# A recurrence pipelined over sixteen units: its state products gathered in one group, its query transposes put ahead of the other blocks

## The chip, the cores and the metric
The kernel runs on one core of a Trainium2 chip. The metric is the device time of one execution, in microseconds (us). The engines are TensorE (PE in the profile's rows, PEld for its weight loads), VectorE (DVE), ScalarE (ACT), GpSimd (POOL) and SyncE (SP). Each runs its own list of instructions in order, and they wait for each other on semaphores.

## The reference, cut to what matters
Two transformer blocks in fp32 on 256 tokens of width 1024. The change lies in the second block's second layer, where an RWKV-style recurrence runs over 256 context and 256 image tokens, for 16 heads of 64 and in two directions:
```
def step(s, inp):
    r_t, w_t, k_t, v_t, a_t, b_t = inp
    sa = jnp.einsum('bhvk,bhk->bhv', s, a_t)
    s = s * w_t[:, :, None, :] + sa[..., None] * b_t[:, :, None, :] + v_t[..., None] * k_t[:, :, None, :]
    return s, jnp.einsum('bhvk,bhk->bhv', s, r_t)
```
`w` and `a` come from low-rank products (`tanh(xw @ w1) @ w2` and the like), `k_d` is `k` scaled by `a`, and the output adds a bonus `sum(r * k_d * r_k) * v` and is normed, gated and projected.

## The kernel before
`rwkv_scan` does the recurrence in chunks of 64 tokens, so that it becomes matmuls. One unit is a pair of heads in one direction: 16 units (`units`), eight chunks each. The work of a unit is spread over five turns of one software pipeline. In turn `s` of the loop, unit `g = s` gets its logits, decays and keys, `f = s-1` is transposed and scored, `l = s-2` has its triangular system inverted, `b = s-3` builds and steps its state, and `e = s-4` finishes its output. The order on each engine is written out by hand, and nothing is planned at run time.

On TensorE, and by the line numbers of the profile, the helpers are: `logits` (L2843, 8 matmuls) and `sums` (L2853, L2856) of g; `turn` (L2872, three groups of four transposes), `scores_ab` (L2882) with the transposes of the queries at its end (L2887), and `scores_kr` (L2904) of f; `lak_values` (L2913), `z` (L2927) and `dx` (L2935) of l, the last two five times each; `gw` (L2948), `mt` (L2957), `kv` (L2965, L2969), `ht` (L2983), `y_inside` (L2993, L2997) and `step` (L3007, six times) of b; `y_state` (L3013, four times), which adds what the states s = 4 to 7 give to a unit's output. Most matmuls work on a 64x64 quarter of the array, four of them side by side; `y_state` uses 128 rows and 64 columns, and the transposes and `sums` the whole array. An fp32 matmul stands in the trace as two, so that a `z` of 16 matmuls shows as x32; transposes stand once.

On VectorE: `add_offsets` (L3120, L3122), `masks` (L3128, L3130), `begin_x` (L3137), `place` (L3147), `turn_x` (three stream transposes, L3158 to L3160), `keys` (L3169, and L3172 for the directions), `exclude` (L3177), `decay_a` (L3181), `decay_r` (L3189), `sum_bonus` (L3194, L3198), `save_ht` (L3203), `save_mt` (L3207), `save_y` (L3216, L3219). On ScalarE: `copy` (L3329, all the moves out of PSUM but those of `gw`), `tanhs` (L3333, L3335), `decays` (L3344, L3345, L3347), `exclusive_decay` (L3354), `state` (L3367, L3371), and the three copies of `gw` (L3408 to L3410).

An inversion level n is a ring over three engines: `z(n)` on TensorE, `save_z` on ScalarE, `dx(n)` on TensorE, which also needs `turn_x(n)`, then `place(n)` on VectorE, and from there `z(n+1)`. Banks and buffers tie the units together: `F` (three PSUM banks) holds in turn the logits, the sums, the transposed blocks and the scores; `AT` and `BT`, into which ScalarE copies the transposed blocks of f, lie on `th_w` and `th_a`, which g still reads. So the copies wait:
```
if f < units - 1:
    act.wait_ge(sums_excl.sem, f + 2)
copy(AT, self.psum[:, F[0], :], turned_a, f + 1, a_saved)
if f < units - 1:
    act.wait_ge(b_ready.sem, f + 2)
copy(BT, self.psum[:, F[1], :], turned_b, f + 1, b_saved)
```
`begin_x(f)` waits for the copy `Lab` (of `scored_ab`) on ScalarE, and `scores_kr(f)` waits for `begin_x(f)`, since it overwrites what that reads.

Of the kernel before, what the change touches and what calls it, by code (L numbers as in the profile page):

```python
# [186 lines left out]
class Program:  # L187
# [2523 lines left out]
    def rwkv_scan(self, values, save_values, values_saved):  # L2711
# [116 lines left out]
        def _(pe):  # L2828
# [30 lines left out]
            def turn(u, b):  # L2859
                if b == 0:  # L2860
                    pe.wait_ge(rt_ready.sem, u + 1)
# [5 lines left out]
                elif b == 2 and u < units - 1:  # L2867
                    pe.wait_ge(sums_excl.sem, u + 2)
# [4 lines left out]
                last.then_inc(*done.up())  # L2873

            def scores_ab(u):
# [9 lines left out]
                pe.wait_ge(k_saved.sem, u + 1)  # L2885
                for t in range(2):
                    last = pe.transpose(self.psum[:, F[2], cols(t)], rt[:, cols(t)], ident[:, :])  # L2887
                last.then_inc(*turned_r.up())

            def scores_kr(u):  # L2890
                d = u % 2
                pe.wait_ge(x_begun.sem, u + 1)
                pe.wait_ge(r_saved.sem, u + 1)
# [13 lines left out]
            def lak_values(u):  # L2907
                i = u // 2
                pe.wait_ge(lak_masked.sem, u + 1)
                pe.wait_ge(r_saved.sem, u + 1)  # L2910
# [123 lines left out]
            values(pe, 3, 1)  # L3034
            for n in range(3):
                turn(0, n)
# [4 lines left out]
            for s in range(2, units + 4):  # L3041
# [5 lines left out]
                if e is not None:  # L3047
                    y_state(e, 6)
# [6 lines left out]
                if b is not None:  # L3055
                    mt(b)
                if e is not None:
                    y_state(e, 7)
                if l is not None:
                    dx(l, 2)  # L3060
                if g is not None:
                    logits(g)
                if s == units + 2:
                    output_gates()
                if b is not None:
                    kv(b)
                    ht(b, 0)
                if l is not None:
                    z(l, 3)
                if b is not None:  # L3070
                    ht(b, 1)
# [4 lines left out]
                if b is not None:  # L3076
                    step(b, 1)
                    y_inside(b)
# [4 lines left out]
                if f is not None:  # L3083
                    turn(f, 0)
                    turn(f, 1)
# [8 lines left out]
                if b is not None:  # L3094
                    step(b, 4)
                    y_state(b, 4)
# [4 lines left out]
                if b is not None:  # L3101
                    step(b, 5)
                    y_state(b, 5)
# [6 lines left out]
        def _(dve):  # L3110
# [5 lines left out]
            def add_offsets(u):  # L3116
# [4 lines left out]
                dve.wait_ge(a_logits.sem, u + 1)  # L3121
                dve.tensor_tensor(tiles(th_a), bank4(F[1]), row(i, 2 + d, 4), ALU.add).then_inc(*a_added.up())  # L3122
# [39 lines left out]
            def keys(u):  # L3162
                dve.wait_ge(a_tanh.sem, u + 1)
                dve.wait_ge(t1_ready.sem, u // 2 + 1)
                if u:
# [4 lines left out]
                    .then_inc(*kd_ready.up())  # L3170
                dve.wait_ge(nk_ready.sem, u // 2 + 1)
# [93 lines left out]
            for s in range(units + 4):  # L3265
# [3 lines left out]
                if l is not None:  # L3269
                    place(l, 1)  # L3270
                    turn_x(l, 2)
# [635 lines left out]
```

## Time and profile before
| what | value |
|---|---|
| median of 3 runs | 2922.47 us (2920.13 to 2925.99) |
| span of the profiled execution, first to last instruction | 2917.6 us |
| the same execution beside the median | its span ends 4.9 us under the median; what lies around the span is in the runs' times and not in the trace |
| PE busy | 2663.8 us, 91% of the span |
| DVE busy / ACT busy / POOL busy | 1366.9 (47%) / 983.7 (34%) / 189.3 us (6%) |
| mean granted TensorE clock | 0.964 of full speed |
| the recurrence in the trace | from about 2041 to 2410 us of the span |

A busy PE is not a PE at its peak: a matmul of a 64x64 tile stands with some 0.22 us from start to end while a new one starts every 0.02 us. So the distance from one group's start to the next one's start tells what a group costs, and busy time doesn't. "Idle before" names what released the engine; "issue" means that the profile shows nothing that it waited for.

### The profile page before, as it was taken

The numbers are of one execution on the slowest core, as the hardware profiler recorded it, in microseconds if no ns is written. First come the engines' busy times: TensorE is split into PE (matmuls) and PEld (weight loads), VectorE is DVE, ScalarE is ACT, GpSimd is POOL, SyncE is SP. The second block draws the span as 40 slices with busy tenths as digits, with TensorE's granted clock in tenths as the row PEclk, the third lists the DMA queues.
The fourth block names the chain that finished last, engine by engine and source line by source line (L and its number), as shares of the span: only waits on it lengthen the run. The fifth ranks groups of instructions, "written<-read, shape, count | busy, mean of one in ns | idle before, by whom it ended". The sixth has DMA issues, their size and how long they took to land.

```text
span 2917.6 us, 56415 instructions
## 1 busy us (share of the span) xinstructions
PE 2663.8 (91%) x24182; PEld 1779.7 (61%) x24182; DVE 1366.9 (47%) x1878; ACT 983.7 (34%) x1705; POOL 189.3 (6%) x195
## 2 busy tenths in 40 slices
PE   8999999999999999999999998899999989766666
PEld 6877877878878878875433333344778865332222
DVE  5776566877866567643100001423777773000001
ACT  4435655444446555531200100202555542000000
POOL 0102000000002000000000000002333310000000
PEclk9999999999999999999999999999999999987787
DMA  8764335776763347642899999822100017999997
GB/s 304 274 258 161 127 131 210 302 267 244 297 236 135 125 166 286 229 176 107 346 421 421 421 421 421 328 81 101 42 11 17 11 47 282 421 421 421 421 419 323
DMA packets 103997, 716.99 MB, mean 246 GB/s; under 512 B 11949, under 2 KB 14381, under 8 KB 19801
## 3 DMA queue, kind: packets, MB, share of 16 engines
q1 hardware_dynamic: 93016, 663.75, 57.8%
q10 hardware_dynamic: 10752, 49.81, 4.5%
q8 instruction: 191, 3.13, 0.4%
q14 instruction: 38, 0.30, 0.0%
HBM read 711.65 MB, written 1.86 MB: 245 GB/s over the span
## 4 chain that ended last, share of the span: by engine, by line
PE 61%; DMA 20%; DVE 10%; ACT 6%; issue 2%; SPq 0%; ACTq 0%; DVEq 0%
DMA weight_ring<-in_stream 20%; PE banks L2130 9%; PE banks L667 7%; PE banks L669 6%; PE banks L668 6%; PE banks L1960 3%; PE banks L2495 3%; PE banks L1103 3%; PE banks L1105 2%; PE banks L1104 2%; PE banks L2539 2%; ACT front L1371 2%; PE banks L1263 1%; PE banks L2935 1%; PE banks L2021 1%
## 5 line engine op out<-in xcount | busy, mean ns | idle before, releaser
L2130 PE MATMUL banks<-weight_ring,scratch 128*32 128x256 f32 (+1 forms) x4256 | 560.3, 507 | 148.6 <-DMA weight_ring<-in_stream 147.0
L2130 PEld LDWEIGHTS banks<-weight_ring,scratch 128*32 128x32 f32 (+1 forms) x4256 | 183.1, 129 | 505.9 <-DMA weight_ring<-in_stream 258.7
L664 DVE TENSOR_TENSOR split_high<-weight_ring,split_high 128x1024 fp32r<-128x1024 f32 x198 | 242.5, 1238 | 124.0 <-ACT split_high L659 121.8
L659 ACT CAST split_high<-weight_ring 128x1024 fp32r<-128x1024 f32 x198 | 206.8, 1052 | 272.8 <-PE banks L669 199.3
L2281 DVE TENSOR_TENSOR scratch<-scratch,banks 128x512 f32<-128x512 f32 (+1 forms) x32 | 17.8, 555 | 561.5 <-PE banks L2130 561.5
L1463 DVE TENSOR_TENSOR split_high<-weight_ring,split_high 128x1024 fp32r<-128x1024 f32 x128 | 160.2, 1262 | 160.9 <-ACT split_high L1356 160.8
L667 PE MATMUL banks<-split_high,features_low 128*128 128x512 f32 x480 | 189.9, 396 | 0.2 <-DVE resid L700 0.2
L669 PE MATMUL banks<-split_high,features_high 128*128 128x512 f32 x480 | 187.1, 390 | 0.0
L668 PE MATMUL banks<-split_high,features_high 128*128 128x512 f32 x480 | 186.8, 389 | 0.0
L1356 ACT CAST split_high<-weight_ring 128x1024 fp32r<-128x1024 f32 x128 | 133.0, 1049 | 150.1 <-PE banks L1105 144.2
L2190 ACT ACTIVATE scratch<-banks 128x512 f32<-128x512 f32 (+1 forms) x32 | 15.7, 491 | 477.7 <-PE banks L2130 477.7
L1103 PE MATMUL banks<-split_high,features_low 128*128 128x512 f32 x392 | 156.5, 399 | 0.3
L1105 PE MATMUL banks<-split_high,features_high 128*128 128x512 f32 x392 | 152.9, 390 | 0.0
L1104 PE MATMUL banks<-split_high,features_high 128*128 128x512 f32 x392 | 152.9, 390 | 0.0
L2192 ACT COPY scratch<-banks 128x512 f32<-128x512 f32 (+1 forms) x32 | 15.3, 479 | 329.5 <-PE banks L2103 329.5
L2289 DVE TENSOR_TENSOR scratch<-banks,scratch 128x512 f32<-128x512 f32 (+1 forms) x32 | 17.9, 558 | 192.4 <-PE banks L2130 192.4
L667 PE MATMUL banks<-split_high,scratch 128*128 128x512 f32 x264 | 103.7, 393 | 1.2 <-DVE resid L700 1.2
L669 PE MATMUL banks<-split_high,scratch 128*128 128x512 f32 x264 | 102.8, 389 | 0.0
L668 PE MATMUL banks<-split_high,scratch 128*128 128x512 f32 x264 | 102.7, 389 | 0.0
L667 PEld LDWEIGHTS banks<-split_high,features_low 128*128 128x128 f32 x480 | 90.1, 188 | 19.5 <-DVE resid L700 0.6
L668 PEld LDWEIGHTS banks<-split_high,features_high 128*128 128x128 f32 x480 | 90.2, 188 | 19.0
L669 PEld LDWEIGHTS banks<-split_high,features_high 128*128 128x128 f32 x480 | 90.1, 188 | 19.0
(448 smaller groups left out, 4870.2 us busy)
## 6 DMA issues: line engine op xcount, KB each, us to landing
weight_ring<-in_stream SPq DMA_DIRECT2D x628, 1024.0 KB, 9.8
scratch<-in_kept ACTq DMA_DIRECT2D x24, 1024.0 KB, 7.6
scratch<-in_pair_rows ACTq DMA_DIRECT2D x8, 448.0 KB, 3.7
scratch<-in_kept ACTq DMA_DIRECT2D x6, 512.0 KB, 5.5
scratch<-in_lora ACTq DMA_DIRECT2D x2, 1536.0 KB, 9.3
front<-in_gain_rows ACTq DMA_DIRECT2D x5, 512.0 KB, 3.7
bias<-bias_rows SPq DMA_DIRECT2D x1, 2304.0 KB
scratch<-in_routing ACTq DMA_DIRECT2D x1, 1040.5 KB, 4.9
```

The source lines that it names most:

```text
L659: act.copy(split[i % 4][0], source(i)).then_inc(*self.rounded.up())
L664: dve.tensor_tensor(lo, source(i), hi.bitcast(F32), ALU.subtract).then_inc(*self.rest.up())
L667: pe.matmul(out, lhs_lo, hi, start=start, stop=False)
L668: pe.matmul(out, lhs_hi, lo, start=False, stop=False)
L669: return pe.matmul(out, lhs_hi, hi, start=False, stop=stop)
L1103: pe.matmul(out, lhs_lo, hi, start=start, stop=False)
L1104: pe.matmul(out, lhs_hi, lo, start=False, stop=False)
L1105: return pe.matmul(out, lhs_hi, hi, start=False, stop=stop)
L1356: act.copy(split[i % 3][0], source(i)).then_inc(*self.rounded.up())
L1463: dve.tensor_tensor(lo, source(i), hi.bitcast(F32), ALU.subtract).then_inc(*self.rest.up())
L1960: last = pe.matmul(self.psum[:, 2 * t + half, :], lhs(k, t), w[:, j * D + half * NB:j * D + (half + 1) * NB], start=(k == 0), stop=(k == K ...
L2130: last = pe.matmul(self.psum[q * M:(q + 1) * M, (GATE, UP, DOWN)[part], 0:W], left, w[j][:, q * W:(q + 1) * W], start=(k == 0), stop=(k == ...
```

## The change
On TensorE the four `y_state` of a unit, before spread over two turns (4 and 5 of b, 6 and 7 of e), become one group of e between `z(l, 2)` and `logits(g)`. The two query transposes leave the end of `scores_ab` and become `turn_queries`, ahead of `turn(f, 0)`, with the waits that this needs. `dx(l, 2)` and `mt(b)` go behind `logits(g)`, both `ht` behind `dx(l, 3)`, and `y_inside` from behind the first `step` to behind the fifth. On VectorE `sum_bonus` goes to the head of the next turn, `add_offsets` ahead of `place(l, 2)`, `save_ht` and `exclude` between `place(l, 3)` and `turn_x(l, 4)`, and `keys` is cut in two: the keys ahead of `place(l, 3)`, the `directions` behind `turn_x(l, 4)`. `decay_r` moves up to before `begin_x`. On ScalarE `decays` goes ahead of `state(b, 0)`, its last part becomes `chunk_decays` behind it, `save_r` goes ahead of the copies into `AT` and `BT`, and `exclusive_decay` from before `save_z(l, 5)` to behind `state(b, 4)`. No operation is added or left out.

The diff, cut to its core:
```
                 elif b == 2:
+                    pe.wait_ge(r_saved.sem, u + 1)
...
+            def turn_queries(u):
+                pe.wait_ge(rt_ready.sem, u + 1)
+                if u < units - 1:
+                    pe.wait_ge(sums_excl.sem, u + 2)
+                else:
+                    pe.wait_ge(lakv_saved.sem, u)
+                for t in range(2):
+                    last = pe.transpose(self.psum[:, F[2], cols(t)], rt[:, cols(t)], ident[:, :])
+                last.then_inc(*turned_r.up())
...
@@ TensorE, turn s of the loop @@
-                if e is not None:
-                    y_state(e, 6)
                 if b is not None:
                     gw(b)
                 if l is not None:
                     dx(l, 1)
                     lak_values(l)
                     z(l, 2)
-                if b is not None:
-                    mt(b)
                 if e is not None:
-                    y_state(e, 7)
-                if l is not None:
-                    dx(l, 2)
+                    for n in range(4, 8):
+                        y_state(e, n)
                 if g is not None:
                     logits(g)
                 if s == units + 2:
                     output_gates()
+                if l is not None:
+                    dx(l, 2)
                 if b is not None:
+                    mt(b)
                     kv(b)
-                    ht(b, 0)
                 if l is not None:
                     z(l, 3)
-                if b is not None:
-                    ht(b, 1)
                 if g is not None:
                     sums(g)
                 if l is not None:
                     dx(l, 3)
                 if b is not None:
+                    ht(b, 0)
+                    ht(b, 1)
                     step(b, 1)
-                    y_inside(b)
                 if l is not None:
                     z(l, 4)
                 if b is not None:
                     step(b, 2)
                 if f is not None:
+                    turn_queries(f)
                     turn(f, 0)
                     turn(f, 1)
...
                     step(b, 4)
-                    y_state(b, 4)
                 if f is not None:
                     scores_ab(f)
                 if l is not None:
                     dx(l, 5)
                 if b is not None:
                     step(b, 5)
-                    y_state(b, 5)
+                    y_inside(b)
                 if f is not None:
                     scores_kr(f)
@@ VectorE, turn s, as it stands after @@
    masks(l), place(l, 1), turn_x(l, 2), sum_bonus(f), save_y(e), add_offsets(g), place(l, 2), turn_x(l, 3),
    save_mt(b), keys(g), place(l, 3), save_ht(b), exclude(g), turn_x(l, 4), directions(g), place(l, 4),
    turn_x(l, 5), decay_r(g), begin_x(f), place(l, 5), turn_x(f, 1), decay_a(g)
@@ ScalarE, turn s @@
+                if g is not None:
+                    decays(g)
                 if b is not None:
                     state(b, 0)
                 if g is not None:
-                    decays(g)
+                    chunk_decays(g)
...
                 if f is not None:
+                    save_r(f)
...
-                if g is not None:
-                    exclusive_decay(g)
                 if l is not None:
                     save_z(l, 5)
                 if b is not None:
                     state(b, 4)
+                if g is not None:
+                    exclusive_decay(g)
                 if f is not None:
                     copy(Lab[f % 2], ...)
-                    save_r(f)
```

## Rows read from the trace of the kernel before

**Rows 1.** The page's head: span and number of instructions.
```profile
span 2917.6 us, 56415 instructions
```
**Rows 2.** Timeline of DVE, `begin_x` alone: start, duration, and idle before it.
```profile
2041.64 0.73 DVE L3137 COPY_PREDICATED scratch<-scratch,banks 128x512 f32<-128x512 uint32 x1 [12.41 <-ACT scratch L3329]
...
2065.72 0.74 DVE L3137 COPY_PREDICATED scratch<-scratch,banks 128x512 f32<-128x512 uint32 x1 [2.96 <-ACT scratch L3329]
...
2369.67 0.73 DVE L3137 COPY_PREDICATED scratch<-scratch,banks 128x512 f32<-128x512 uint32 x1 [2.41 <-ACT scratch L3329]
```
**Rows 3.** Timeline of PE over the second half of one turn.
```profile
2210.54 0.67 PE L2935 MATMUL banks<-scratch 64*64 64x32 f32 x32
2211.02 0.31 PE L3007 MATMUL banks<-scratch 64*64 64x64 f32 x4
2211.17 0.40 PE L2993 MATMUL banks<-scratch 64*64 64x64 f32 x8
...
2212.78 1.09 PE L2872 MATMUL banks<-ident,scratch 128*128 128x128 f32 x8
2213.80 0.67 PE L2935 MATMUL banks<-scratch 64*64 64x32 f32 x32
...
2215.61 0.31 PE L3007 MATMUL banks<-scratch 64*64 64x64 f32 x4
2215.85 0.43 PE L3013 MATMUL banks<-scratch 128*64 128x128 f32 x2
2216.21 1.33 PE L2882 MATMUL banks<-scratch 64*64 64x64 f32 x64
2217.47 0.44 PE L2887 MATMUL banks<-ident,scratch 128*128 128x128 f32 x2
2217.84 0.67 PE L2935 MATMUL banks<-scratch 64*64 64x32 f32 x32
...
2219.07 1.13 PE L2904 MATMUL banks<-scratch 64*64 64x128 f32 x48
...
2220.05 0.25 PE L2927 MATMUL banks<-scratch 64*64 64x32 f32 x2
```
**Rows 4.** Timeline of PE: three of its pauses, all in the first half of a turn.
```profile
2179.13 1.15 PE L2913 MATMUL banks<-scratch 64*64 64x64 f32 x32 [0.36 <-DVE scratch L3128]
...
2201.89 0.86 PE L2913 MATMUL banks<-scratch 64*64 64x64 f32 x22 [0.57 <-issue]
...
2205.87 0.94 PE L2843 MATMUL banks<-scratch 64*128 64x128 f32 x11 [0.65 <-issue]
```
**Rows 5.** DMA queues, 2100 to 2300 us: packets, MB, share.
```profile
q8 instruction: 51, 0.84, 1.7%
```
**Rows 6.** Groups by line and form, 2100 to 2300 us, DVE: busy, mean ns, idle.
```profile
L3147 DVE COPY_PREDICATED scratch<-scratch,banks 128x128 f32<-128x128 uint32 x92 | 24.7, 326 | 15.5 <-PE banks L2935 15.4
...
L3158 DVE STREAM_TRANSPOSE scratch<-scratch 128x256 f32<-128x256 f32 x37 | 16.4, 443 | 1.0
...
L3177 DVE TENSOR_TENSOR scratch<-banks,scratch 128x512 f32<-128x512 f32 x9 | 6.2, 692 | 0.3
```
**Rows 7.** The same view, ACT.
```profile
L3329 ACT COPY scratch<-banks 128x512 f32<-128x512 f32 x45 | 25.5, 587 | 8.0 <-DVE scratch L3177 4.8 <-PE banks L2913 2.3 <-PE banks L2882 0.5
...
L3371 ACT ACTIVATE scratch<-banks,small 64x64 f32<-64x64 f32 x72 | 22.3, 310 | 11.5 <-PE banks L3007 10.6
L3329 ACT COPY scratch<-banks 128x256 f32<-128x256 f32 x55 | 20.2, 368 | 11.5 <-PE banks L2927 11.2
...
L3354 ACT ACTIVATE scratch<-scratch 128x512 f32<-128x512 f32 x9 | 6.5, 722 | 0.2
```
**Rows 8.** Timeline of PE and of DVE in the last unit's turn.
```profile
2393.53 0.69 PE L2957 MATMUL banks<-scratch 64*64 64x64 f32 x32 [1.88 <-ACT scratch L3410]
...
2401.09 0.69 DVE L3207 TENSOR_TENSOR scratch<-banks,scratch 128x512 f32<-128x512 f32 x1 [2.19 <-PE banks L2969]
```
**Rows 9.** Windows: PE, PEld, DVE, ACT, POOL busy, granted clock, DMA.
```profile
2100.00:2150.00 50.00, 47.69 (x1620) 41.05 (x1620) 38.87 (x93) 29.62 (x76) 20.64 (x19) 1.00 0.07 23
...
2394.00:2398.00 4.00, 4.00 (x23) 1.82 (x16) 3.90 (x8) 3.12 (x5) 0.00 (x0) 0.57 0.02 4
```

More of the change, by code:

```diff
@@ L2873, in turn, with turn_queries @@
                 last.then_inc(*done.up())
+            def turn_queries(u):
+                pe.wait_ge(rt_ready.sem, u + 1)
+                if u < units - 1:
+                    pe.wait_ge(sums_excl.sem, u + 2)
+                else:
+                    pe.wait_ge(lakv_saved.sem, u)
+                for t in range(2):
+                    last = pe.transpose(self.psum[:, F[2], cols(t)], rt[:, cols(t)], ident[:, :])
+                last.then_inc(*turned_r.up())
             def scores_ab(u):
@@ L3054, in _ @@
                     z(l, 2)
-                if b is not None:
-                    mt(b)
                 if e is not None:
-                    y_state(e, 7)
-                if l is not None:
-                    dx(l, 2)
+                    for n in range(4, 8):
+                        y_state(e, n)
                 if g is not None:
@@ L3268, in _ @@
                     masks(l)
-                if l is not None:
                     place(l, 1)
                     turn_x(l, 2)
+                if f is not None:
+                    sum_bonus(f)
                 if e is not None:
                     save_y(e)
+                if g is not None:
+                    add_offsets(g)
                 if l is not None:
@@ L3276, in _ @@
                     turn_x(l, 3)
-                if g is not None:
-                    add_offsets(g)
                 if s == units + 2:
@@ L3284, in _ @@
                     save_mt(b)
+                if g is not None:
+                    keys(g)
+                if l is not None:
+                    place(l, 3)
+                if b is not None:
                     save_ht(b)
@@ L3302, in _ @@
                     turn_x(l, 5)
+                if g is not None:
+                    decay_r(g)
                 if f is not None:
@@ L3313, in _ @@
                     decay_a(g)
-                if g is not None:
-                    decay_r(g)
-                    sum_bonus(g)
         @self.block.scalar
@@ L3436, in _ @@
                     save_z(l, 3)
+                if g is not None:
+                    decays(g)
                 if b is not None:
@@ L3459, in _ @@
                     copy(KT, self.psum[:, F[2], :], turned_k, f + 1, k_saved)
-                if g is not None:
-                    exclusive_decay(g)
                 if l is not None:
@@ L3465, in _ @@
                     state(b, 4)
+                if g is not None:
+                    exclusive_decay(g)
                 if f is not None:
```

44 lines of the change are left out of this document (22 added, 22 removed).

## The prediction
> **What bounds the kernel now.** I read the page for the span, then the windows, then the timelines of single engines over whole turns, and the chain of waits last. The recurrence is 13% of the span [rows 1], and only it changes. Its sixteen `begin_x` mark its turns. From the second to the last they stand 14 turns apart, (2369.67 - 2065.72) / 14 = 21.71 us each; the first turn takes 24.08 [rows 2]. TensorE is busy 47.69 of 50 us there at full clock [rows 9], so it looks like the bound. But its groups, counted from start to start, show where a turn really goes.
>
> I cut a turn at `dx(l, 3)`, 2210.54. From there to `scores_kr` at 2219.07 are 8.53 us, and to the next turn's `z(l, 1)` at 2220.05 another 0.98 [rows 3]. This half is 9.51 us with next to no pause. The half from `z(l, 1)` to `dx(l, 3)` is the rest, 21.71 - 9.51 = 12.2 us, and here the pauses lie. One is a wait of `lak_values` for `masks` (0.36 us of visible idle). Others have no releaser: 0.57 us inside `lak_values` and 0.65 inside `logits`, in the middle of groups [rows 4]. Their resumptions are 3.98 us apart. The instruction queue brings 51 packets in 200 us, one per 3.92 us, 0.84 MB or 16 KB each [rows 5], and TensorE takes 1620 matmuls and 1620 loads per 50 us [rows 9], which are 254 instructions in 3.92 us. So one packet is one block of some 256 instructions, and a pause of this kind is TensorE at the end of a block whose successor hasn't come. TensorE lives close to the pace of its own instructions.
>
> [...]
>
> **The change part by part.**
>
> *State products.* An isolated `y_state` starts 0.24 us after the `step` before it and holds its successor back 0.36 us, where a `step` before 64x64 work takes 0.15 (2211.02 to 2211.17): it costs 0.24 + 0.36 - 0.15 = 0.45 us, four of them 1.80. The nearest row of a group of eight instructions on the whole array is the two `turn`s, 1.02 us from 2212.78 to 2213.80 [rows 3]. With the same entry, 1.02 + 0.24 - 0.15 = 1.11 us. The group saves 0.69 us a turn. Two of the four leave the half before `dx(l, 3)` with 0.90 and four come in with 1.11: that half gets +0.21, the other -0.90.
>
> [...]
>
> *Query transposes.* Alone they take 0.37 us [rows 3] and a switch; ahead of `turn` they are two more of a row, 2/8 of 1.02 = 0.26. I count -0.2 in the second half.
>
> *Both `ht`* move across the cut. No row has them alone. They are 16 instructions on half of the quarters; between `step` and `step` 32 instructions of `dx` take 0.48 [rows 3], and I take 0.42, at least 0.24. The first half gets -0.42, the second +0.42.
>
> *`masks`* no longer stands behind `decay_r` and `sum_bonus`. That removes `lak_values`' wait: 0.36 us visible every second turn, about twice that from start to start (a stall is seen only after the last matmul has ended), so -0.35 a turn. `add_offsets` ahead of `place(l, 2)` lets `sums` start without a wait for the tanh, -0.1.
>
> First half: +0.21 - 0.42 - 0.35 - 0.1 = -0.66, to 11.54 us. `mt`, `dx(l, 2)` and `logits` change places at no cost, as long as `place(l, 2)` ends under `mt` and `kv`: VectorE is free after `add_offsets`, about 1.3 us after the logits, and `dx`, `mt`, `kv` after them take over 2.
>
> Second half, by TensorE alone: 8.53 - 0.90 - 0.2 + 0.42 = 7.85 us to `scores_kr`. But here the other engines set the end. `scores_kr` needs `begin_x`, that `Lab`, and in front of `Lab` now stands one unbroken chain, in us after `dx(l, 3)` starts:
> - `dx` ends and is seen: 0.73; `place(l, 3)` twice 0.25: 1.23; `save_ht` 0.33: 1.56; `exclude` 0.61: 2.17; `turn_x` three transposes of 0.46: 3.55; `directions` to its end 0.69: 4.27 [rows 6]. Only then may ScalarE copy `BT`.
> - ScalarE: `BT` 0.59, `state(3)` two of 0.31 and a gap, 0.66, `KT` 0.61, `save_z` 0.34, `state(4)` 0.66, `exclusive_decay` 0.63, `Lab` 0.59 [rows 7]. Together 4.08: 8.35.
> - `begin_x` 0.73 and its semaphores [rows 2]: 9.18.
>
> Inputs of these steps come earlier: `scored_ab` at about 7.1, `turned_k` at 5.2. So `scores_kr` starts at 9.18, not 7.85: TensorE waits there for over a us, in place of a turn's 8.53 before. The half grows by 0.65. This is where the stall goes that the shorter list of TensorE makes. `turn_queries`, which waits for `exclude` (2.17 + 0.13), and `dx(l, 4)`, behind `turn_x`, wait a little too, under this cover. Behind `scores_kr` stand `step(b, 6)` and the next `z`.
>
> So far -0.66 + 0.65 = 0. What is left is the block fetch. While TensorE waits a us before `scores_kr`, its next block arrives, and the pause at the next boundary is less. Of pauses of 0.57 and 0.65 in a turn [rows 4] I give back 0.25; the bounds are 0 and 0.6. Steady turns: 14 x -0.25 = -3.5 us.
>
> *The ends.* In the last unit's turn `mt` waited 1.88 us for the copies of `gw`; now the state products and `output_gates` stand before it and fill this wait. VectorE waited 2.19 us in `save_mt` for `kv` [rows 8], so up to 2.2 us can come back; the gates also ran at a granted clock of 0.57 right behind that idle time [rows 9] and may run at full clock without it. I take -2.2 (bounds 0 and -2.2). The first turn, 2.37 us longer than the later ones, has `sums` waiting for the tanh; ordered ahead, it gives 0.6 (bounds +1 and -2.4).
>
> Sum: -3.5 - 2.2 - 0.6 = -6.3 us. The span of 2917.6 becomes 2911.3, the same 4.9 us lie around it as between span and median, and the median of 2922.47 becomes 2916.2.
>
> POOL and the queues: `decay_b` waits for `directions`, some 4 us later than now, and is needed in the next turn only. The one DMA in the recurrence, the pair rows, stays behind the decays.
>
> **The rivals.**
> - *TensorE gets all it is relieved of.* [...] Against it: the chain consists of measured durations. It decides from where `Lab` starts within 0.2 us after `scores_ab`. Chance 0.2.
> - *Slower: the fetch paces the first half.* If that half is as long as its blocks take to come, its -0.66 isn't realized, while the +0.65 of the chain is. Half of that loss is 14 x +0.4 = +5.6, with the ends at their worst 2929; with the ends as taken 2925.5. For it: two boundaries in a row with pauses, 3.98 us apart. Against it: the wait before `scores_kr` is itself time to fetch. It decides once the fetch leaves under 0.3 of the 0.66. Chance 0.19.
> - *It cancels.* The two halves balance at zero and nothing comes back from the fetch; only the ends gain: 2919.7. Chance 0.26.
> - My forecast, -6.3: 0.35.
>
> **How the numbers follow.** No change is within 0.2%, 5.8 us, which is about what runs that spread over 5.9 us can tell. The forecast's own range, 2912 to 2920, lies on both sides of 2916.6, more on the faster side: 0.25 and 0.1. With the first rival: faster 0.45. With the third: same 0.36. Slower 0.19. The range takes in the first rival with its ends and half of the second: 2907 to 2926.
>
> **What would show it.** In the trace after: one group of x8 at L3013 between `z` and `logits`, 1.1 us from start to start; no wait of L2913 for L3128; L3137's start 8.4 us after `dx(l, 3)` (before: 7.75), ScalarE without a gap from `BT` to `Lab`; an idle time of TensorE before L2904 of 0.5 us or more, released by L3137; the turn at 21.45. The prediction is wrong if L3137 follows `scores_ab` at once, if the pauses in the first half grow, or if the last turn's `mt` still waits.

## The result, and the profile after
The changed kernel takes 2930.29 us (median of 11 runs, 2925.77 to 2932.34), the kernel before 2922.32 us beside it (11 runs): a ratio of 1.0033, 95% interval 1.0024 to 1.0043. It is slower by a third of a percent, and the prediction said faster by a fifth. The profiled execution's span grew from 2917.6 [rows 1] to 2930.5 us, 12.9 us, more than the 8 us between the medians.

The page's head of the changed kernel:
```profile
span 2930.5 us, 56446 instructions
## 1 busy us (share of the span) xinstructions
PE 2659.7 (91%) x24182; PEld 1788.7 (61%) x24182; DVE 1366.3 (47%) x1878; ACT 988.1 (34%) x1705; POOL 182.9 (6%) x195
```
The same matmuls, copies and vector operations; TensorE is even busy 4 us less. `begin_x` again marks the turns (it is L3142 here). Timeline of DVE, that line alone:
```profile
2041.86 0.73 DVE L3142 COPY_PREDICATED scratch<-scratch,banks 128x512 f32<-128x512 uint32 x1 [5.99 <-ACT scratch L3340]
...
2062.89 0.72 DVE L3142 COPY_PREDICATED scratch<-scratch,banks 128x512 f32<-128x512 uint32 x1 [1.08 <-ACT scratch L3340]
...
2384.47 0.73 DVE L3142 COPY_PREDICATED scratch<-scratch,banks 128x512 f32<-128x512 uint32 x1 [1.52 <-ACT scratch L3340]
```
Against [rows 2], the first turn takes 21.03 us (24.08 before), the other fourteen (2384.47 - 2062.89) / 14 = 22.97 us each (21.71), and what follows the last `begin_x` is 1.9 us shorter (2930.5 - 2384.47 against 2917.6 - 2369.67). So -3.0 + 14 x 1.26 - 1.9, and 0.2 ahead of the recurrence: +12.9. All of the loss lies in the steady turns, 1.26 us each.

Where in a turn? Timeline of PE over most of one turn of the changed kernel. L2933 is `z`, L2941 `dx`, L3019 `y_state`, L2881 the query transposes, L2871 `turn`, L2891 `scores_ab`, L2910 `scores_kr`, L2954 `gw`:
```profile
2189.33 0.67 PE L2933 MATMUL banks<-scratch 64*64 64x32 f32 x32 [1.65 <-issue]
...
2191.77 0.67 PE L2941 MATMUL banks<-scratch 64*64 64x32 f32 x32
...
2194.42 0.41 PE L2881 MATMUL banks<-ident,scratch 128*128 128x128 f32 x2 [0.36 <-DVE scratch L3184]
2194.67 1.04 PE L2871 MATMUL banks<-ident,scratch 128*128 128x128 f32 x8
...
2199.14 0.62 PE L2891 MATMUL banks<-scratch 64*64 64x64 f32 x26 [0.78 <-issue]
...
2202.72 0.46 PE L2910 MATMUL banks<-scratch 64*64 64x64 f32 x16 [0.56 <-issue]
...
2204.11 1.10 PE L2954 MATMUL banks<-scratch 64*64 64x128 f32 x32 [0.37 <-ACT scratch L3384]
...
2207.49 0.66 PE L3019 MATMUL banks<-scratch 128*64 128x128 f32 x8
2208.08 1.16 PE L2843 MATMUL banks<-scratch 64*128 64x128 f32 x16
```
The group of `y_state` is there, and from its start to `logits` it takes 0.59 us, half of what I had reckoned. But TensorE now pauses without a releaser for 1.65, 0.78 and 0.56 us, three boundaries of instruction blocks in less than one turn. That they are boundaries can be counted in the trace, over TensorE's loads, matmuls and semaphore instructions in order of start. There are 48,980 (24,182 loads, 24,182 matmuls, 616 others), and the instruction queue brings 191 packets of 16 KB: 48,980 / 191 = 256.4 per packet. Of the 35 gaps over 0.55 us between two starts from 2070 to 2370 us, 32 end at the 194th instruction or a multiple of 256 behind it; before, 14 of 20. In each of the sixteen traces this place is the commonest end of such gaps, from 10 of 38 (e5) to 36 of 36 (e3), where no other has more than two. e2, below, has 1024 TensorE instructions more than the kernel before and 195 packets instead of 191; e1 has 1008 fewer than the changed kernel and 187. So a packet is a block of 256 instructions here.

That a pause at a boundary is a wait for the packet shows in the packets' times. Over the sixteen traces, from 2070 to 2370 us, 1167 blocks have one fetch starting in them. At the 405 of them with a gap of more than 0.4 us at their end, TensorE goes on 2.15 to 2.98 us after the start of that fetch, and of the 762 others only one ends sooner than 2.14 us after it. The view of waits over 2070 to 2370 us sums the pauses up (us in total, times, longest). The kernel before:
```profile
PE banks L2913 <- DVE scratch L3128: 4.3, 6, 1.1
PE banks L2927 <- issue: 4.1, 7, 1.3
PE banks L2904 <- DVE scratch L3137: 1.6, 7, 0.2
PE banks L2935 <- issue: 1.6, 4, 0.7
PE banks L2957 <- issue: 1.5, 3, 0.6
```
and the changed one:
```profile
PE banks L2933 <- issue: 9.4, 9, 1.6
PE banks L2881 <- DVE scratch L3184: 4.7, 13, 0.4
PE banks L2954 <- ACT scratch L3384: 3.6, 10, 0.4
PE banks L2891 <- issue: 3.4, 4, 0.9
PE banks L3013 <- issue: 2.6, 2, 1.6
PE banks L2941 <- issue: 2.6, 5, 0.8
...
PE banks L2910 <- DVE scratch L3142: 2.1, 4, 0.7
```
The wait of `lak_values` for `masks` (L2913 for L3128) is gone, as predicted. In its place stand new waits of `turn_queries` (in all 13 turns) and `gw` (ten times), 0.36 us each, and the pauses without a releaser have more than doubled: all "issue" rows of the view come to 11.1 us before and 28.5 after. The last line is `scores_kr` waiting for `begin_x`: not over a us in every turn, but 2.1 us in four turns. Of the instruction queue, 49 packets come in the 200 us from 2100 instead of 51 [rows 5].

By the prediction's own cut, mean of 13 turns by their starts in the two traces: the half from `z(l, 1)` to `dx(l, 3)` went from 12.16 to 11.77 us, and the half from `dx(l, 3)` to the next `z(l, 1)` from 9.67 to 11.28. So the loss lies in the second half. In the four turns where nothing disturbs that half it is 10.32, against 9.51 before; block pauses and the clock add the rest. I call a gap of more than 0.4 us between two starts at a block boundary a block gap. Over the 13 turns they sum to 12.1 us in the first halves and 1.9 in the second before, and to 21.3 and 15.3 after.

The second thing that is new is the granted clock. Before, it stayed at 1.00 from 2067 us to the end of the steady turns. After, it fell to 0.50 five times in the steady turns, and rose again each time. One of these stretches, and the stretch behind it (windows: PE, PEld, DVE, ACT, POOL busy, granted clock, DMA):
```profile
2125.00:2128.40 3.40, 3.13 (x42) 2.83 (x44) 2.04 (x5) 1.81 (x5) 1.59 (x2) 0.52 0.02 5
2130.00:2133.00 3.00, 2.56 (x136) 2.42 (x129) 1.15 (x3) 2.86 (x8) 0.30 (x1) 1.00 0.02 5
```
and what TensorE did there:
```profile
2125.27 0.66 PE L2881 MATMUL banks<-ident,scratch 128*128 128x128 f32 x2 [0.36 <-DVE scratch L3184]
2125.72 1.91 PE L2871 MATMUL banks<-ident,scratch 128*128 128x128 f32 x8
```
The eight transposes take 1.84 us from start to start instead of 1.01. Four of the five falls came right behind the new wait ahead of `turn_queries`. The fifth, at 2374.3 us and twice as long, came behind a pause at a block boundary:
```profile
2373.76 0.32 PE L2933 MATMUL banks<-scratch 64*64 64x32 f32 x8 [1.95 <-issue]
```
In the second profile of the same kernel (e12, below) only one of five falls stands at that wait; each of the other four came within 3 us behind a pause of 1.5 to 1.7 us without a releaser. Nine of the fourteen steady turns hold no fall, and their mean is 22.68 us. By this comparison the clock explains 22.97 - 22.68 = 0.3 us of a turn's 1.26, and the other 1 us lies at full clock.

### The profile page after: what moved, and what is told of

The parts are those of the page before. It is cut to its first block, busy times and chain, and to the rows that moved or that the text cites. A ratio compares the mean times of both kernels' runs of the same rounds, so it can differ in the third digit from the quotient of the medians.

```text
span 2930.5 us, 56446 instructions
## 1 busy us (share of the span) xinstructions
PE 2659.7 (91%) x24182; PEld 1788.7 (61%) x24182; DVE 1366.3 (47%) x1878; ACT 988.1 (34%) x1705; POOL 182.9 (6%) x195
## 4 chain that ended last, share of the span: by engine, by line
PE 63%; DMA 20%; DVE 9%; ACT 5%; issue 3%; SPq 0%; ACTq 0%; DVEq 0%
DMA weight_ring<-in_stream 20%; PE banks L2130 8%; PE banks L667 6%; PE banks L669 6%; PE banks L668 6%; PE banks L2495 3%; PE banks L1960 3%; PE banks L1103 3%; PE banks L1105 2%; PE banks L1104 2%; PE banks L2539 2%; ACT front L1371 2%; PE banks L2941 1%; PE banks L1263 1%; PE banks L2933 1%
## 5 line engine op out<-in xcount | busy, mean ns | idle before, releaser
L2192 ACT COPY scratch<-banks 128x512 f32<-128x512 f32 (+1 forms) x32 | 15.3, 479 | 333.8 <-PE banks L2103 333.8
L3340 ACT COPY scratch<-banks 128x256 f32<-128x256 f32 (+1 forms) x176 | 80.5, 470 | 74.1 <-PE banks L2933 40.7
L668 PEld LDWEIGHTS banks<-split_high,features_high 128*128 128x128 f32 x480 | 90.2, 188 | 19.0
```

What stands on the lines that cost most here:

```text
L668: pe.matmul(out, lhs_hi, lo, start=False, stop=False)
```

## The experiments
Two theories stood at the start. A: the turn is set by work and waits, above all by the chain over VectorE and ScalarE that the prediction added up. B: the turn is set by the arrival of instruction blocks. Later C (the granted clock) and D (two limits of one length) came in. Each experiment ran beside the kernel before on its chip, and ratios are to that. A turn's length comes from one profiled execution: the changed kernel's two profiles have steady turns of 22.97 and 22.73 us, and 22.68 and 22.27 without a fall of the clock (e12). Differences of that size between two profiles say little.

**Less for TensorE under a wait (e1).** `y_inside` left out of the changed kernel:
```
                     step(b, 5)
-                    y_inside(b)
+                    pe.wait_ge(ht_saved.sem, b + 1)
```


> The changed kernel with y_inside left out (its 64 TensorE instructions a turn are not issued, so the output lacks the part of a unit's own chunks). Where it stood, TensorE waits for begin_x anyway. Theory A, the chain over VectorE and ScalarE sets the turn: nothing comes back, 2930 within 3 us. Theory B, the arrival of instruction blocks sets it: a quarter of a block of 256 less is a quarter of 3.8 us, 0.95 us a turn, 14 us over 15 turns: 2916.


Measured: 2933.75 us, ratio 1.0032 (1.0018 to 1.0046), the same as the changed kernel. By the time alone this is theory A. The trace says something else. First and last steady `begin_x`, and the window over the steady turns:
```profile
2062.44 0.72 DVE L3142 COPY_PREDICATED scratch<-scratch,banks 128x512 f32<-128x512 uint32 x1 [1.02 <-ACT scratch L3340]
...
2383.52 0.73 DVE L3142 COPY_PREDICATED scratch<-scratch,banks 128x512 f32<-128x512 uint32 x1 [1.74 <-ACT scratch L3340]
```
```profile
2070.00:2370.00 300.00, 254.50 (x8801) 225.29 (x8794) 217.49 (x512) 169.08 (x403) 94.85 (x95) 0.94 0.04 12
```
A steady turn is 22.93 us, as in the changed kernel, but the clock is 0.94 in this window (0.98 in the changed kernel's): it fell for 2.9 us of a turn. The seven turns without a fall have a mean of 21.79, which is 0.89 less than the 22.68 of the changed kernel and 0.48 less than the 22.27 of its second profile. Theory B had said 0.95 for 64 instructions. So a gain of B's kind stands in the turns without a fall, and the others lost it again, by the clock (theory C) or by the idle times of 0.9 to 1.8 us that stand ahead of six of the eight falls; this run doesn't part the two.

**More instructions, hardly more work (e2)**, on the kernel before, at the head of the third `z`:
```
+                if n == 3:
+                    filler()
...
+            def filler():
+                for t in range(4):
+                    for g, c in quads:
+                        pe.matmul(self.psum[half(g ^ c), LB + g, 256 + 2 * t:258 + 2 * t], ident[half(c), 0:HD], ident[half(c), 0:2],
+                                  start=True, stop=True)
```


> The kernel before with 16 small matmuls more a turn (64 more TensorE instructions, 64x64 by 2 columns, into unused columns, at the head of the third z). Theory A, TensorE's own work and the engines around it set the turn: at most the 0.28 us that 16 matmuls of dx or half a z take, 4 us in all: 2926. Theory B, block arrival: 0.95 us a turn, 14 us: 2936.


Measured: 2941.31 us, ratio 1.0062 (1.0049 to 1.0075), 19.7 us over the kernel before. That is more than either theory said and far from A's 4. (A's price was set too low: in the trace the filler's starts take 0.50 us, so A should have said 7.)
```profile
2064.82 0.73 DVE L3145 COPY_PREDICATED scratch<-scratch,banks 128x512 f32<-128x512 uint32 x1 [2.96 <-ACT scratch L3337]
...
2389.36 0.74 DVE L3145 COPY_PREDICATED scratch<-scratch,banks 128x512 f32<-128x512 uint32 x1 [2.01 <-ACT scratch L3337]
```
The steady turn is 23.18 us; the nine turns without a fall of the clock have a mean of 22.76, 1.06 over the kernel before. 64 instructions that do next to nothing cost 1 us where their own starts take 0.50. This is the clearest evidence for B.

**The chain made shorter (e3)** in the changed kernel: `directions(g)` back behind `keys(g)`, `exclusive_decay(g)` behind the copy `Lab`:
```
                     keys(g)
+                    directions(g)
...
-                if g is not None:
-                    directions(g)
...
-                if g is not None:
-                    exclusive_decay(g)
...
                          scored_ab, f + 1, lab_saved)
+                if g is not None:
+                    exclusive_decay(g)
```

> The changed kernel with directions back behind keys, ahead of place(l, 3), and exclusive_decay behind the copy Lab: the chain from dx(l, 3) to Lab gets 0.7 + 0.6 us shorter and Lab follows scores_ab at once. Theory A: the 0.74 us a turn between scores_ab and begin_x that the change added comes back, 10 us: 2920. Theory B: blocks still arrive every 3.8 us, so less than half of it does: 2925 to 2930, unless the granted clock no longer falls in the recurrence (4 falls of 3.4 us cost some 6 us).


Measured: 2933.23 us, ratio 1.0035 (1.0026 to 1.0044): nothing came back, A's 2920 is missed by 13 us. The turns without a fall are 22.57 instead of 22.68. `begin_x` did come sooner, 8.35 us after `dx(l, 3)` in the mean instead of 9.05, so the chain got shorter; but the turn kept its length. The chain alone wasn't what bounded it.

**The grouping alone (e4)**, on the kernel before:
```
-                if e is not None:
-                    y_state(e, 6)
...
-                    y_state(e, 7)
+                    for n in range(4, 8):
+                        y_state(e, n)
...
-                    y_state(b, 4)
...
-                    y_state(b, 5)
```


> The kernel before with one part of the change: the four y_state of unit e in one group, where y_state(e, 7) stood. Three isolated groups go, 0.69 us of TensorE a turn. Theory A, TensorE's work sets the turn: 10 us faster, 2912. Theory B, block arrival: the number of instructions is the same, so nothing, 2922 within 4 us.


Measured: 2923.90 us, ratio 1.0010 (1.0001 to 1.0020). The 10 us of theory A are not there; if anything it is 0.1% slower. Its `begin_x` comes 7.8 us after `dx(l, 3)` as before, though `scores_ab` now starts 0.6 us sooner: in this half the chain was the limit before the change too. And the first half grew by 0.4 us, though it got less work. The block gaps of both halves sum to 21.2 us over 13 turns, 14.0 before: time that was saved stands there as pauses.

**`y_inside` back (e5)** in its old place, in the changed kernel:
```
                     step(b, 1)
+                    y_inside(b)
...
                     step(b, 5)
-                    y_inside(b)
```

> The changed kernel with y_inside back behind the first step, between sums and the transposes, its place before the change. Theory B2: a turn costs the sum over its blocks of 256 TensorE instructions of the larger of what the block takes to execute and some 3.8 us to fetch; the change put sums, the waits for exclude and turn_x and the transposes into one block of 5 to 6 us, and y_inside's 64 fast instructions in between shorten it by up to 0.8 us a turn, of which half is seen: 2924. Theory A (the wait before scores_kr sets the turn): the 0.83 us then lie ahead of the transposes, nothing gained, 2930 or a little more.


Measured: 2926.83 us, where the kernel before has 2918.22 on that chip: 1.0039 (1.0024 to 1.0055). A miss for the expected gain. Its profiled execution, 2921.7 us of span, is a low one. In it TensorE stands 1.45 us a turn before `scores_kr`, waiting for `begin_x`:
```profile
PE banks L2910 <- DVE scratch L3142: 18.9, 13, 1.6
```
This is the wait that the prediction had put into the changed kernel. And the block gaps of the second halves are nearly gone: 1.6 us (2 gaps) over 13 turns, where the changed kernel has 15.3 us (14). One kind of standing still has taken the place of the other.

**`y_inside` late (e6)**, alone, on the kernel before (with the wait for `ht_saved` that `y_state(b, 4)` then needs):
```
                     step(b, 1)
-                    y_inside(b)
...
                     step(b, 4)
+                    pe.wait_ge(ht_saved.sem, b + 1)
                     y_state(b, 4)
...
                     step(b, 5)
+                    y_inside(b)
                     y_state(b, 5)
```

> The kernel before with y_inside alone moved behind the fifth step. Theory B2: the slow instructions, sums and transposes, come closer together, and the turn gets 0.3 to 0.5 us longer: 2928. Theory A: the same work in another place, 2922 within 3 us.


Measured: 2927.96 against 2918.22, ratio 1.0042 (1.0028 to 1.0055), as much as the whole change costs. The time fits B2, but the trace suggests a plainer cause. In it `begin_x` keeps its place, and `y_inside` stands behind it:
```profile
2218.35 0.40 PE L2997 MATMUL banks<-scratch 64*64 64x64 f32 x8
2218.68 0.43 PE L3013 MATMUL banks<-scratch 128*64 128x128 f32 x2
2219.04 1.13 PE L2904 MATMUL banks<-scratch 64*64 64x128 f32 x48
```
From `begin_x` to `scores_kr` it is 1.6 us instead of 0.8. Behind the first `step` its 0.83 us had lain under the time that `place(l, 3)` takes, where TensorE would have waited; behind the fifth it lies on the path. No run parts this from B2, but the block gaps of both halves hardly grew, 14.0 us before and 16.4 here.

**The wait filled (e7).** e1 again, with two matmuls in place of `y_inside`:
```
+            def filler():
+                for h in range(2):
+                    pe.matmul(self.psum[half(1), Y, 0:SEQ], Sbd[half(0), 0, half(1)], self.lora2[half(0), 0, 0:SEQ], start=False, stop=False,
+                              skip_group_check=True)
...
-                    y_inside(b)
+                    pe.wait_ge(ht_saved.sem, b + 1)
+                    if b < units - 1:
+                        filler()
```


> The changed kernel with y_inside left out, as in the first experiment, and in its place two matmuls of 64x64 by 256 columns (8 instructions, about 0.86 us of TensorE, a zero stationary operand added to the output bank, so that they change nothing) under the wait before scores_kr. Theory C, the granted clock falls because TensorE stands idle in this kernel, and without y_inside it fell in 2.9 us of a turn instead of 1.5: with the wait filled it falls less, the 0.9 us a turn that the blocks give back are kept, and the time is 2920. Without theory C it is the 2934 of the first experiment.


Measured: 2911.68 us, ratio 0.9987 (0.9977 to 0.9997). It does more than e1, 0.86 us of TensorE a turn, and is faster: e1 is 12.1 us over the kernel before beside it, this one 6.5 under. Its `begin_x` and its window:
```profile
2065.30 0.72 DVE L3149 COPY_PREDICATED scratch<-scratch,banks 128x512 f32<-128x512 uint32 x1 [1.05 <-ACT scratch L3347]
...
2363.90 0.73 DVE L3149 COPY_PREDICATED scratch<-scratch,banks 128x512 f32<-128x512 uint32 x1 [1.53 <-ACT scratch L3347]
```
```profile
2070.00:2370.00 300.00, 267.25 (x9576) 232.57 (x9571) 232.01 (x549) 179.00 (x430) 95.03 (x95) 0.99 0.04 12
```
The turn is 21.33 us. The clock is 0.99 instead of 0.94, and the turns without a fall are 21.22. That the fillers keep the clock up is what C had said. But the pauses without a releaser fell too, from 31.8 us in e1 to 14.6 here, and the turns without a fall got 0.57 us shorter, which isn't the clock's. How much of the gain is the clock's is not shown.

**The ends alone (e8)**, on the kernel before: `add_offsets(g)` earlier in turn s = 2, and `output_gates` ahead of `mt(b)` in the last unit's turn:
```
-                if b is not None:
+                if b is not None and s < units + 2:
                     mt(b)
...
                     output_gates()
+                    mt(b)
...
                     save_y(e)
+                if s == 2:
+                    add_offsets(g)
...
-                if g is not None:
+                if g is not None and s != 2:
                     add_offsets(g)
```

> The kernel before with what the change did at its two ends alone: in the loop's first turn (s = 2) add_offsets ahead of place(l, 2), in the last unit's turn output_gates ahead of mt. The middle turns are untouched. The changed kernel's profile has the first turn 3.0 us shorter and everything behind the last begin_x 1.9 us shorter; if these belong to the two orders, this kernel is 4 to 5 us faster than the one before: 2917.


Measured: 2917.80 against 2918.22, ratio 1.0000 (0.9990 to 1.0009). A miss. Its profile has the first turn at 26.6 us, longer than before, and everything behind the last `begin_x` 5 us shorter. So the 3.0 us at the first turn don't come from that order alone, and what these two ends give together can't be told from nothing.

**Chain short and `y_inside` back together (e9):** the diffs of e3 and e5 in one kernel.

> The changed kernel with both undone that each alone gave nothing: the chain is short (directions behind keys, exclusive_decay behind Lab) and y_inside stands behind the first step. Theory D, two limits of nearly the same length: with y_inside back the turn waits for the chain (TensorE stood 1.45 us a turn before scores_kr), with the chain short it waits for blocks; only both together shorten it. Steady turn 21.7 us or less, 0 to 6 us faster than the kernel before. Against it: if the grouping and the transposes ahead cost by themselves, it stays 0.2 to 0.3% slower than before.


Measured: 2925.91 against 2919.71, ratio 1.0026 (1.0012 to 1.0040). Waits of PE, 2070 to 2370 us:
```profile
PE banks L2910 <- DVE scratch L3142: 9.5, 12, 0.9
PE banks L2933 <- issue: 8.3, 8, 1.7
PE banks L2999 <- DVE scratch L3210: 5.6, 14, 0.4
```
Turns without a fall have a mean of 21.97, 0.3 to 0.7 under the changed kernel's two profiles; all steady turns 22.32, and the clock fell in 1 us of a turn. The second halves have 3 block gaps, 2.0 us, much as in e5. Theory D had said 21.7 us or less and a kernel faster than the one before: a miss. The time is 1 us under the changed kernel's beside it (e12), with intervals that overlap, so it shows no gain either.

**The query transposes back (e10)**, on the kernel of e9; `decay_r(g)` and `save_r(f)` go back with them:
```
             def scores_ab(u):
...
+                pe.wait_ge(k_saved.sem, u + 1)
+                for t in range(2):
+                    last = pe.transpose(self.psum[:, F[2], cols(t)], rt[:, cols(t)], ident[:, :])
+                last.then_inc(*turned_r.up())
...
-                    turn_queries(f)
                     turn(f, 0)
```

> The kernel of e9 with the query transposes back at the end of scores_ab (with decay_r behind decay_a and save_r behind Lab, as before the change). If the transposes ahead, which wait 0.36 us a turn for exclude and put ten transposes in a row, cost more than the 0.2 us that they save, this is faster than e9, by 0.15 us a turn, 2 us. If they pay, it is 3 us slower. Under block arrival alone: no difference, within 3 us.


Measured: 2924.44 us, ratio 1.0016 (1.0007 to 1.0025), 1.5 us under e9 where 2 were expected; the intervals overlap. It shows no sign that the transposes ahead pay.

**The `y_state` spread again (e11)**, on the kernel of e9:
```
-                    for n in range(4, 8):
-                        y_state(e, n)
+                    y_state(e, 7)
```
with `y_state(e, 6)`, `y_state(b, 4)` and `y_state(b, 5)` back in their old places.

> The kernel of e9 with the four y_state spread as before the change (two of e, two of b). The grouping saves 0.69 us of TensorE a turn: if TensorE's own work counts, this is 10 us slower than e9. If grouping costs as it did alone on the kernel before (22.1 instead of 21.7 us a turn), this is 4 to 6 us faster than e9.


Measured: 2930.65 us, ratio 1.0035 (1.0024 to 1.0047), 4.7 us over e9, neither the 10 of its own work nor a gain. The granted clock fell for 1.7 us of a turn here and for 1.0 in e9, and the turns without a fall are equal (22.01 and 21.97). The intervals overlap: whether the grouping pays here is open, and the 0.69 us a turn of its own work are not there.

**The changed kernel once more (e12)**, with no edit, beside e9 to e11.

> The changed kernel itself, beside e9 to e11 on the same chip: 0.33% over the kernel before, as measured first, within 0.1%.


Measured: 2926.94 against 2919.71, ratio 1.0032 (1.0020 to 1.0044). Its profile has a span of 2924.4, steady turns of 22.73 and 22.27 without a fall: one profiled execution differs from the next by 6 us, and the 22.68 above is a high one. Its halves are 11.87 and 11.06 us (11.77 and 11.28 in the first profile), so the place of the loss is the same in both.

**The wait ahead of `turn_queries` filled (e13)**, in the changed kernel:
```
+            def filler():
+                pe.matmul(self.psum[half(0), F[0], 0:SEQ], ident[half(0), 0:HD], self.lora2[half(0), 0, 0:SEQ], start=True, stop=True)
...
+                    filler()
                     turn_queries(f)
```


> The changed kernel with one matmul of 64x64 by 256 columns (4 instructions, about 0.43 us of TensorE, into a free bank) ahead of turn_queries, under its wait for exclude. In the profile of the changed kernel the granted clock fell four times in the recurrence, each time right behind this wait of 0.36 us, and the turns it fell in took 1.5 us more. Theory C: with the wait filled the clock falls less there, and the time is 3 to 6 us under the changed kernel's, 2920 to 2924 where the kernel before has 2920. Without it: 0 to 6 us more than the changed kernel, since the matmul is additional work.


Measured: 2927.49 against 2920.59, ratio 1.0023 (1.0014 to 1.0032), against 1.0033 and 1.0032 for the changed kernel: the intervals overlap, and the 3 to 6 us of theory C are not shown. What is clear is the clock: it fell in 0.5 us of a turn instead of 1.5 and 1.7, once in the steady turns, behind a pause of 1.91 us. The steady turn is 22.69 us (22.97 and 22.73), and the pauses without a releaser are 31.5 us (28.5 and 25.2). So in this one profile the clock stayed up longer, and most of the turn's loss stayed too.

**The same matmul where no wait is (e14)**, in the kernel before:
```
+                    filler()
                     turn(f, 0)
```

> The kernel before with the same matmul ahead of turn(f, 0), where TensorE does not wait and the clock does not fall. TensorE's own work: 0.43 us a turn and a switch, 7 us. Block arrival with a slow block there already: the same, since the block that holds sums and the transposes takes longer than its fetch. 2927 where the kernel before has 2920.


Measured: 2923.86 against 2920.59, ratio 1.0008 (0.9994 to 1.0022); its turn is 22.02 us, 0.31 over the kernel before. The time is 3.3 us more where 7 were expected, and the interval takes in no change at all.

## Why the prediction was wrong
Point by point, in its own order.

*What bounds the kernel.* "TensorE lives close to the pace of its own instructions" was right, and the prediction then didn't take it seriously. A steady turn has 1437 TensorE instructions, semaphores with them, which is 5.61 blocks. Where two boundaries in a row both have a pause (over 0.4 us), they are 3.84 us apart (median of 151 such pairs from 2070 to 2370 us in the sixteen traces, nine in ten from 3.47 to 4.46). 5.61 x 3.84 us is 21.5, an estimate, against the 21.71 of the kernel before. It is no hard floor: 4 of 76 blocks before took under 3.4 us.

*State products.* The group costs 0.59 us, not 1.11: `y_state` of the two chunks write different halves of `psum`'s rows (`half(c)`), and in the group their records start in pairs, 0.01 us apart. The relief was 0.5 us larger than reckoned, and still nothing came of it, here or alone (e4).

*Query transposes.* Of the -0.2 in the sum, 0.11 comes from the rows (0.37 - 0.26); the rest is for the switch, and no run shows it. In the traces the two transposes take 0.37 us from start to start before and 0.25 ahead of `turn` where the clock is full, which is 0.12, and e10 shows no sign of a gain.

*`lak_values`' wait* went away as said; `sums` waits for nothing.

*The first half* was to shrink by 0.66 us and shrank by 0.39 (12.16 to 11.77), although the block gaps in it grew, from 12.1 to 21.3 us over 13 turns. "If the pauses in the first half grow" was a sign of being wrong that the prediction had named.

*The chain* was to move `begin_x` from 7.75 to 8.39 us after `dx(l, 3)`, and the second half was to grow by 0.65. Undisturbed, `begin_x` stands at 8.56 and the half grows by 0.81 (10.32 against 9.51), so the chain was added up nearly right. (3.55 + 0.69 is 4.24, not 4.27, and the second rival's 2925.5 should be 2925.3; both change nothing.) But the mean of `begin_x` is 9.05, and the half grows by 1.61: this term is 1 us a turn too small.

*The step that failed* is "TensorE waits there for over a us", and with it "What is left is the block fetch [...] I give back 0.25", with its bounds of 0 and 0.6, both on the side of a gain. The wait was to be the time in which the next block arrives. In the trace it is 2.1 us in four of 13 turns, 0.16 us a turn. TensorE reaches `scores_kr` late, because it has already stood still at block boundaries on the way: the block gaps of the second halves sum to 1.9 us before and 15.3 after, over 13 turns. So a fetch term that was priced at -0.25 us a turn was a loss, and the largest one. What the runs show in its place: a block hardly ever ends sooner than 2.14 us after the start of the fetch in it (one of 1167), and neither less work in us (e4, whose block gaps grew from 14.0 to 21.2 us) nor a shorter chain (e3, 22.57 instead of 22.68 us in turns without a fall) shortens the turn by what it was relieved of. e2 and the clean turns of e1 give the price of instructions, 1.06 us and 0.5 to 0.9 us for 64 of them, a quarter of a block. Where `y_inside` stands back in its old place (e5, e9) a wait of 1.45 and 0.8 us a turn before `scores_kr` is there, the block gaps of the second half are nearly gone, and the time is the same within its interval. Why the fetch term changed its sign with this order, and whether it is the place of `y_inside`'s 64 fast instructions that does it, is argued from these traces and not shown by a run.

The move of `y_inside` was also priced at nothing. Alone on the kernel before (e6) it moves `scores_kr` from 8.61 to 9.33 us after `dx(l, 3)` and costs 0.42% in time.

The rival "the fetch paces the first half" had the right cause, with 0.19, and priced it at +0.4 us a turn. It had the wrong half: that one kept 0.39 of its 0.66, and the +1.26 us a turn lie in the other.

In the chances and in the range's low end stands the first rival too, "TensorE gets all it is relieved of", with 0.2. No run shows a least distance between two fetches that would give its time: in the trace before they start 3.28 us apart at the shortest and 3.78 in the median, from 2070 to 2370 us. What the runs showed in its place: with three isolated `y_state` a turn gone, 0.69 us by the rows, the kernel before was 0.1% slower (e4).

*What the prediction didn't have at all* is the granted clock. At a granted clock of 0.50 the eight transposes take 1.84 us instead of 1.01. The falls stand behind a new wait or behind a block pause, and e13, with the wait filled, has one where the changed kernel has five. Its price is small beside the rest: 0.3 us a turn by the turns without a fall, and e13's time doesn't tell it from nothing. Each of the changed kernel's two profiles has 5 falls in the steady turns, four and one of them at the new wait; in the kernel before's only the first begins at half clock, for 0.9 us. What makes the clock fall is not shown beyond that.

*The ends* were shorter in the changed kernel's profile by 3.0 and 1.9 us where 0.6 and 2.2 were said, but e8 gives them no order as their cause.

*What stays open.* The parts don't add up: `y_inside` late costs 0.42% alone on the kernel before, its return brings nothing that can be measured in the changed one, and the grouping costs 0.1% alone and nothing clear beside the rest. With two limits and a clock that falls behind waits and pauses, each undoing meets another bound; that is argued, not shown. e10, the variant nearest to the kernel before, is still 0.16% slower, and no experiment says which of its orders on VectorE that is. Only e7 was faster than the kernel before, and it leaves work out. So no version that beats both was found.

## What to carry to other kernels
- Where TensorE issues many short matmuls, divide its instructions in the trace by the packets of the instruction queue (here 48,980 by 191, 256.4), and see how far apart the packets come, before its work is counted in us. Here boundaries in a row with a pause were 3.84 us apart in the median. The shorter and better covered orders tried gave nothing (e3, e4); 64 instructions more cost 1.06 us a turn (e2).
- Two orders of the same work can differ in time, here by 8 us (2922.32 and 2930.29). Before a wait is counted on to hide a block's fetch, ask whether TensorE will get there early enough to wait at all; here it didn't in nine of 13 turns.
- If leaving work out changes nothing, look at the granted clock and at the pauses without a releaser before calling that work hidden: in e1 the clock was 0.94 instead of 0.98 over the steady turns, and those pauses 31.8 us instead of 28.5.

## What the runs showed of the hardware
A pause of TensorE at a block's end can follow a long block. The block that began at 2193.73 us took 5.41 us, with the wait and the ten transposes in it, and TensorE still paused 0.78 us at its end. The fetch in it starts 2.94 us after its first instruction; over 72 blocks of that trace, from 2070 to 2370 us, the median is 1.22 us, and eight of ten lie between 0.99 and 2.01. TensorE had then started 107 of the block's 256 instructions; the median of the 72 blocks is 107 too, with 16 and 200 as ends. And it went on 2.47 us after the start of the fetch, within the 2.15 to 2.98 of all pauses. My guess from these numbers is that the fetch is asked for only when TensorE has got some way into a block, so that the wait ahead of `turn_queries` delayed it and turned into a pause inside `scores_ab`. No experiment tried it by itself.

Two matmuls a turn that write nothing new took a kernel from 12.1 us over the kernel before to 6.5 us under it (e1 and e7); clock and block pauses changed together. In fp32, two `y_state` (128*64 in the rows) that write different halves of `psum`'s rows overlap: the eight records of four take 0.59 us, where the two records of one alone held the engine for 0.36.
